# Gate, u, b and d projections of a hybrid encoder layer: pairs of feature tiles as seven block products, with attention moved ahead of them

### Which function is being tuned?

```python
mod = (silu(c) @ w_ada + b_ada)
sh1, sc1, g1, sh2, sc2, g2 = split(mod, 6)
h = ln(x) * (1 + sc1) + sh1
z = h @ w_in
ya = spatial_gating(z[..., OFF_A:OFF_B])   # gelu(u) * (ws @ ln(gelu(v)) + bs), chunks of 128 tokens
yb = multiscale_pool(z[..., OFF_B:OFF_C])  # 4 windows, then a 128x128 mix each, times b_scale
yc = attention(z[..., OFF_C:OFF_D])        # 8 heads, 2 kv heads, head dim 64, within a group
yd = short_conv(z[..., OFF_D:OFF_G])       # bg * conv3(cg * x)
gates = sigmoid(z[..., OFF_G:]).reshape(..., 4, D)
merged = sum over branches i of gates[i] * (y_i @ p_i)
x = ln(ALPHA * x + g1 * (merged @ w_o), ln1_g, ln1_b)
h = ln(x) * (1 + sc2) + sh2
y = expert_choice(h)                       # 16 experts, capacity 2T/16, SwiGLU, D_FF 1024
x = ln(ALPHA * x + g2 * y, ln2_g, ln2_b)
```

### Which lines change?

**Pairs.** The 52 feature tiles become 26 pairs. For a pair, `hT` is cut in two along features and in two along tokens (b11, b12, b21, b22: 4 contraction tiles, 640 tokens each), and the weights of the two feature tiles in two along features. Where eight block products would be plain, seven are made (P1 to P7), of sums of blocks: t1 to t4 of the tokens, made once by DVE; s2, s3, s4 and one in place of the weights, made by DVE for each pair (`weight_sums`, four subtractions or additions of 128x512). The results are put together by ACT (two copies of P1) and DVE (seven additions of 128x640, `summed`).

**Blocks.** A block product is two halves of 320 tokens with 4 contraction tiles. It goes into two of eight PSUM banks (`bank_pair`), so four blocks can be in hand; PE waits for `block_used` before it writes a pair of banks again. The products with p become four blocks of the same form (p11 to p12), laid among the seven.

**Order.** Attention comes right after the front, then gates of C, u, b, gates of A, d, gates of D, mix, gates of B. The 16 chunks of the modulation move from merges B and D into the eight steps with 256 keys, two a step, through three slots. Pooling of b moves from DVE to POOL. The addition of bs and the product with u are laid among the blocks of u. `w_o` is loaded when the seventh block of the last pair is done. There are ten buffers for the last output rows in place of eight.

```diff
+        PLAIN = ("P1", "P2", "P6", "P7", "P4", "P5", "P3")
+        GATED = ("P1", "P2", "P6", "p11", "P7", "P4", "P5", "p21", "P3", "p22", "p12")
+        LATE = PLAIN + ("p11", "p21", "p22", "p12")
...
+            def load_pair(pr):
+                if pr.n >= 2:
+                    sp.wait_ge(block_done, made(pairs[pr.n - 2], "P3"))
+            def load_p(pr):
+                if pr.n:
+                    sp.wait_ge(block_done, max(made(q, "p12") for q in pairs[:pr.n] if q.gate))
+            def load_mod(chunk):
+                if chunk >= MOD_SLOTS:
+                    sp.wait_ge(mod_parts_done, MOD1 + chunk - MOD_SLOTS + 1)
...
-            def product(par, freed, w, count, k_tiles, rhs):
-                if freed is not None:
-                    pe.wait_ge(result_used[par], freed)
-                pe.wait_ge(w[1], count)
-                for lo, n in BLOCKS:
-                    for k in range(k_tiles):
+            def block_product(block, a, b):
+                _, dst, free = block
+                pe.wait_ge(block_used, free)
+                for h in range(2):
+                    for k in range(KH):
+                        last = pe.matmul(dst[:, h, :], a[:, k, :], b[:, k, HN * h:HN * h + HN], start=k == 0, stop=k == KH - 1)
+                last.then_inc(block_done, 1)
...
+            for pr in pairs:
+                if pr is FIRST_OF[1]:
+                    mix()
+                if pr is FIRST_OF[0]:
+                    pe.wait_ge(ya_ready, 8)
+                    pe.wait_ge(spatial_used, TILES)
+                if pr is FIRST_OF[3]:
+                    pe.wait_ge(conv_done, 4)
+                pair(pr)
...
+            def conv_pair(pr, nxt):
...
+                own.did(dve.tensor_tensor(z_conv[:, 1:1 + HT], z_conv[:, 1:1 + HT], flat1, ALU.mult))
+                own.did(dve.tensor_tensor(z_conv[:, 1 + HT:1 + T_PROMPT], flat2[:, 0:mid], flat3[:, 0:mid], ALU.mult))
+                dve.tensor_tensor(z_conv[:, T_PROMPT + 3:T + 3], flat2[:, mid:HT], flat3[:, mid:HT], ALU.mult).then_inc(conv_taken, 1)
+                dve.wait_ge(conv_taken, j + 1)
+                weight_sums(nxt, 1)
...
+                own.did(dve.tensor_scalar(taps[:, 1:n - 1], z_conv[:, 0:n - 2], tap[0], None, ALU.mult))
+                for q in (1, 2):
+                    own.settle()
+                    own.did(dve.scalar_tensor_tensor(out=taps[:, 1:n - 1], ...))
```

More of the change, by code:

```diff
@@ new lines, in build, with next_block @@
+        pairs += gate_pairs(3) + gate_pairs(1)
+        N_PAIRS = len(pairs)
+        late = pairs[-1]
+        y_of = {0: y0, 1: y1, 2: y0, 3: y0}
+        last_in_bank = [-1] * 4
+        blocks = itertools.count()
+        def next_block(banks):
+            bank = min(range(banks), key=lambda i: last_in_bank[i])
+            free, m = last_in_bank[bank] + 1, next(blocks)
+            last_in_bank[bank] = m
+            return m, bank_pair[bank], free
+        PLAIN = ("P1", "P2", "P6", "P7", "P4", "P5", "P3")
@@ new lines, in build @@
+        GATED = ("P1", "P2", "P6", "p11", "P7", "P4", "P5", "p21", "P3", "p22", "p12")
+        LATE = PLAIN + ("p11", "p21", "p22", "p12")
+        P_USE = ("p11", "p21", "p22", "p12")
+        g0 = p0 = m0 = 0
+        for n, pr in enumerate(pairs):
+            if pr.branch == 1 and pr.i == 0:
+                mix_blocks = [next_block(4) for q in range(8)]
+            pr.n, pr.g0, pr.m0 = n, g0, m0
+            pr.order = LATE if pr is late else GATED if pr.gate else PLAIN
+            pr.block = {name: next_block(3 if pr.kind == "u" else 4) for name in pr.order}
+            g0 += 4 if pr.gate or pr.kind == "u" else 0
+            if pr.gate:
+                p0 += 96 if pr.branch == 2 else 32
+                m0 += 4 if pr.branch != 2 else 0
+            pr.p_in = p0
@@ new lines, in _ @@
+            for pr in pairs:
+                nxt = pairs[pr.n + 1] if pr is not late else None
+                if pr.gate:
+                    gate_pair(pr, nxt)
+                elif pr.kind == "u":
+                    u_pair(pr, nxt)
+                elif pr.kind == "cx":
+                    conv_pair(pr, nxt)
+                    if pr.first % 2:
+                        conv_end(pr.first)
+                else:
+                    plain_pair(pr, nxt)
+                    if pr.kind == "bg":
+                        dve.wait_ge(block_used, made(pr, "P3"))
+                        conv_end(pr.first)
@@ L1608, in _ @@
[L1608 to L1612 removed]
+            mod_sum(MOD_CHUNKS - 1)
+            def block_product(block, a, b):
[5 more added lines that the diff above has]
+                last.then_inc(block_done, 1)
@@ new lines, in p_product, with spatial @@
+            def p_product(pr, name, f, t):
+                pe.wait_ge(p_tiles_in, pr.p_in)
+                block_product(pr.block[name], p_tile[f], y_of[pr.branch][:, :, HT * t:HT * t + HT])
+            def spatial(t):
+                if t >= 2:
+                    pe.wait_ge(spatial_used, t - 1)
+                elif not t:
+                    pe.wait_ge(block_used, pairs[4].block["P1"][0])
+                    pe.wait_ge(v_ready, TILES)
+                for g in range(4):
+                    last = pe.matmul(sv_ps[t % 2][:, g, :], vln[:, t, g * P:(g + 1) * P], wsT[:, g, :], start=True, stop=True)
+                last.then_inc(spatial_done, 1)
```

785 lines of the change are left out of this document (428 added, 357 removed).

### What does the profiler show before the change?

One profiled execution on the slowest core, in us unless ns is written; L12 is line 12 of the kernel. 1 busy time (PEld: TensorE's weight loads), 2 busy tenths in 40 slices (PEclk: granted clock), 3 DMA queues, 4 the chain that ended last, 5 costly groups with the idle time before them and its releaser, 6 DMA issues.

```text
span 2815.9 us, 31447 instructions
## 1 busy us (share of the span) xinstructions
PE 2663.2 (95%) x12812; PEld 1696.8 (60%) x12812; DVE 700.8 (25%) x1392; ACT 395.2 (14%) x728; POOL 343.5 (12%) x448
## 2 busy tenths in 40 slices
PE   6999999999999999989989999928999999999993
PEld 3555555555555555546665554417887887887782
DVE  2552230001110101127760116780000000000004
ACT  1321000010000000017760001110000000000003
POOL 1331000000000000004430002201111111111102
PEclk8999999999999999999999999968999999999997
DMA  7001011101121212210004012345778777877864
GB/s 253 27 11 34 23 41 30 33 15 30 30 86 60 71 60 71 71 30 2 1 1 149 28 51 87 117 183 176 240 256 280 252 257 260 272 248 253 273 205 159
DMA packets 216945, 332.72 MB, mean 118 GB/s; under 512 B 7009, under 2 KB 97409, under 8 KB 216881
## 3 DMA queue, kind: packets, MB, share of 16 engines
q1 hardware_dynamic: 208752, 309.62, 31.9%
q0 software_dynamic: 8128, 22.23, 3.1%
HBM read 305.58 MB, written 26.25 MB: 118 GB/s over the span
## 4 chain that ended last, share of the span: by engine, by line
PE 88%; DVE 4%; POOL 3%; ACT 2%; DMA 1%; issue 1%; SPq 0%; POOLq 0%; ACTq 0%; DVEq 0%
PE PS L1490 42%; PE PS L1719 20%; PE PS L1739 8%; PE PS L1462 6%; PE PS L1625 5%; POOL RT L613 3%; PE PS L1732 2%; ACT RT L829 2%; PE PS L1579 1%; DMA R<-in_w_ada_dram 1%; PE PS L1408 1%; PE PS L1696 1%; DVE top_i L1297 0%; DVE RT L1300 0%; DVE RT L1295 0%
## 5 line engine op out<-in xcount | busy, mean ns | idle before, releaser
L1490 PE MATMUL PS<-R,RW 128*128 128x512 f32 (+1 forms) x2496 | 900.5, 522 | 0.5 <-ACT RQ L727 0.5
L1490 PEld LDWEIGHTS PS<-R,RW 128*128 128x128 f32 x2496 | 472.9, 190 | 419.5 <-issue 398.1
L1719 PE MATMUL PS<-RQ,R 128*128 128x160 f32 x3072 | 428.3, 299 | 0.0
L1719 PEld LDWEIGHTS PS<-RQ,R 128*128 128x128 f32 x3072 | 421.5, 190 | 0.0
L613 POOL TENSOR_SCALAR RT<-RT,small 128x1024 f32<-128x1024 f32 (+1 forms) x40 | 98.5, 2462 | 1134.8 <-DVE small L1168 1134.8
L1739 PE MATMUL PS<-R,RQ 128*128 128x512 f32 x512 | 224.0, 595 | 0.0
L1462 PE MATMUL PS<-R,RW 128*128 128x512 f32 (+1 forms) x480 | 177.3, 527 | 3.5 <-ACT RW L719 3.5
L1105 DVE TENSOR_TENSOR RT<-RT,PS 128x1280 f32<-128x1280 f32 x24 | 35.7, 1488 | 575.7 <-PE PS L1490 575.7
L549 POOL TENSOR_TENSOR carried<-half 128x1 f32<-128x1 f32 x155 | 52.2, 337 | 1010.4 <-DVE RQ L1337 552.7
L1330 DVE TENSOR_TENSOR RQ<-RQ,PS 128x160 f32<-128x160 f32 x128 | 41.1, 321 | 517.7 <-ACT RQ L894 517.7
L1739 PEld LDWEIGHTS PS<-R,RQ 128*128 128x128 f32 x512 | 96.0, 190 | 121.4 <-issue 121.4
(11 more groups left out here) (215 smaller groups left out, 1912.9 us busy)
## 6 DMA issues: line engine op xcount, KB each, us to landing
R<-in_e_w_dram SPq DMA_DIRECT2D x80, 2048.0 KB, 10.9
RV<-in_e_w_dram SPq DMA_DIRECT2D x16, 2048.0 KB, 7.8
RW<-in_w_in_dram SPq DMA_DIRECT2D x52, 512.0 KB, 3.8
RT<-in_w_ada_dram SPq DMA_DIRECT2D x16, 1024.0 KB, 5.6
RW<-in_p_all_dram SPq DMA_DIRECT2D x24, 256.0 KB, 2.9
RY<-in_x_dram SPq DMA_DIRECT2D x10, 512.0 KB, 3.5
R<-in_x_dram SPq DMA_DIRECT2D x10, 512.0 KB, 3.5
y_rows<-RW SPq DMA_DIRECT2D x10, 512.0 KB, 2.7
```

The source lines that it names most:

```text
L1490: last = pe.matmul(res[par][:, lo:lo + n], w[0][:, k, :], rhs[:, k, lo:lo + n], start=k == 0, stop=k == k_tiles - 1)
L1719: last = pe.matmul(ab_ps[j % 2][:, m, :], w_half[c][:, k, (j % 4) * P:(j % 4 + 1) * P], xgT[:, k, :], start=k == 0, stop=k == KD - 1)
```

### How fast was the old version?

| | us |
|---|---|
| median of 3 runs | 2815.36 |
| lowest to highest | 2814.68 to 2816.89 |
| profiled execution, its time | 2817.69 |
| span in the profiled execution | 2815.9 |
| PE busy | 2663.2 (95%) |
| DVE busy | 700.8 (25%) |
| ACT busy | 395.2 (14%) |
| POOL busy | 343.5 (12%) |

### Did it help?

Run time went down by 3.8%.

The changed kernel takes **2709.8 us** (median of 4 runs, 2707.9 to 2710.1) against 2815.4 us before (4 runs): a ratio of 0.9623, interval 0.9606 to 0.9639. That is 105.6 us less; 97.7 were forecast. Run again beside other kernels it took 2709.0 us. The profiled execution has a span of 2706.0 us, 109.9 under the span before.

What follows compares the result with a forecast made beforehand. The prediction took PE, busy for 95% of the span, as the bound. Its terms summed to -97.7 us, taking the span from 2815.9 to 2718.2 us and the forecast median to 2718 us; 8-in-10 range 2696 to 2758 us.

Steps and rivals of the forecast that it cites:

- Products and p products: 26 pairs of seven 4.31 us blocks replace 52 products, -109.5 us; 32 products with p become 64 blocks, +0.8 us.
- Chunks in the steps with 256 keys: Chunks moved into these eight steps, priced by 13 remaining loads: 50.3 us for the stage, +28 us, bounds +22 and +55.
- Wait for the convolution: PE's first block of D waits 9.7 us for DVE, then 3.0 us of cold clock: +12.7 us, bounds +6 and +16.
- Chunks out of B and D: Merges B and D lose 16 chunks at 1.65 us each: -26.4 us.
- spatial: Ten groups of matmuls and their waits, 13.6 us, become 9.8 us laid among the blocks of u: -3.8 us.
- Seams: The first pair's token sums and PE's waits at the turn of u to b: +3 us, from 0 to +8.
- Front and entry: Entry to attention: PE's 1.45 us idle before its first scores and a merge's drain go, a wsT copy comes: -1 us.
- Wait ahead of the rows: At the end of the merges, PE's 4.64 us wait shortens because DVE's last addition is 640 wide, not 1280: -1.5 us.
- The fuller gain: Rival, chance 0.14: steps with 256 keys at their lower bound, convolution passes overlapping or PE's restart free, -6 each: 2706 us.
- Half clock in the sample steps: Rival, chance 0.19: PE falls to half clock between loads in the steps with 256 keys, 22 us more: 2740 us.
- Missed hand-overs: Rival, chance 0.05: one load or sum some 2 us late at each of 26 pairs, +52 us: 2770 us.
- exposed hand-overs: Rival, chance 0.03: PE waits for its pair of banks at each of 246 blocks, +295 us: about 3013 us.

Runs made afterwards that it cites:

- The experiment with eight blocks: The changed kernel with P1 of every pair computed twice into the same banks, eight blocks in place of seven: 2820.8 us, ratio to before 1.0019.
- The experiment with three loads: The changed kernel with only three loads of the chunks' weights; the other 13 chunks multiply what is in the slots: 2701.3 us.
- the early chunks: The changed kernel with chunks 0 to 3 in the last four steps with 1024 keys, the other twelve in the steps with 256 keys: 2721.2 us.
- the kernel with 24 more passes: The changed kernel with 24 more DVE passes of 640 columns behind the sum of P7 in each of 15 gate pairs: 2834.6 us, ratio to before 1.0076.

### Why was the prediction right?

*Products and p products, -108.7 forecast, -109.4 measured.* The straight line through the widths 512 and 160 gave 4.31 us a block and the trace 4.307. The experiment with eight blocks shows that this one term is the gain.

*Chunks in the steps with 256 keys, +28 forecast, +24.3 measured.* The mechanism was right: a stream of 13 loads. Mis-sized was the choice between the two limits: I took them to add up in part (50.3 us), and the stage lasted the 46.6 us of the stream alone (46.8 in my sum). The experiment with three loads shows the other limit at 39.7 us; I had 44, since I counted copies that lie beside PE's work. By the sign that I had set, 47 to 53 us up to the last weighted sum, it was 46.3 us, just short.

*Wait for the convolution, +12.7 forecast, 8.87 + 2.54 = 11.4 measured.* Right by its steps; the hops between engines were 0.1 us in place of 0.9 (DVE's own work 8.78 us, PE's wait 8.87), and the cold clock 2.54 in place of 3.0. That the wait could be nearly free elsewhere, I had not said.

*Chunks out of B and D, spatial.* -26.4 cannot be seen by itself in the new trace; it is part of the products' stretch, which the other terms fill to within 1 us. Spatial: 8.9 us now, against 13.4 before (from the first of its matmuls to the next product), -4.5 for -3.8.

*Seams, +3 forecast.* 1088.78 less 1059.5, 8.87, 2.54, 8.9 and 8.6 for the mix leaves 0.4 us. *Front and entry, -1 forecast, -3.8 in the trace*, of which 3.2 are the start, as said above. *Wait ahead of the rows, -1.5 forecast, -1.6 measured*: the addition half as wide, and `w_o` in time.

The 8 us between forecast and median are thus 3.7 us of chunks and 5.5 us among the products (0.7 for the blocks, 1.3 for the convolution, 0.7 for the spatial work, 2.6 for the seams, 0.2 unassigned), less what the spread of the runs hides. All of these errors go the same way, so the number is not a balance of large misses.

*The rivals.* The fuller gain came in part: the chunks' stage ended between its lower bound of +22 and the +28 taken, the convolution's wait not near its low bound. The prediction's lower end of 2696 us counts the convolution's saving twice; 2718 less 6 for the chunks, 6.7 for the wait at its low bound and 3 for the seams is 2702. The measured time lies above both. Half clock in the sample steps did not come: the clock was 1.00 with waits of up to 0.82 us between bursts. The Trainium skill, TensorE: Matmul & The Clock Gate, section "HAM oscillation — how this bites in real kernels", has a PE that waits for DMA between bursts start each of them cold; in its example these waits are some 3 to 5 us long, far longer than here, so this trace does not contradict it and only shows that the shape alone is not enough. In the trace of the early chunks, where the gaps are waits for ACT, one of the three bursts behind gaps of 2.70 us was cold and two were not. Missed hand-overs and exposed hand-overs did not come: two pairs of banks are enough, and one would have cost 332 us.

### What carries over to other kernels?

Where PE is the bound and its stream has no gaps, a matmul that is not made is worth its whole time, and the sums that replace it are free as long as the PSUM banks carry PE through the longest single absence of the engine that empties them: 8.6 us at a time cost nothing at 14 of 15 places, 20.6 us cost some 7.5 us at each of 14 (5.27 us of waiting and 1.9 to 3.0 us of cold clock). Put a wait at the first instruction that needs it, and look in the other engine's list for what stands behind an instruction that waits for you. Work that is moved beside a stage has two limits there, its loads and its matmuls; here the longer one counted, not their sum.

### What did the runs show of the hardware?

**DVE and POOL hold each other up.** In the kernel with 24 more passes, the first gate pair of A lies beside the pooling on POOL. Timelines of DVE and of POOL there:

```profile
849.06 32.47 DVE L1250 TENSOR_TENSOR RT<-RT 128x640 f32<-128x640 f32 x24
```

```profile
849.26 9.22 POOL L677 TENSOR_TENSOR RT<-RT 128x1308 f32<-128x1308 f32 x3
```

The same 24 passes took 32.5 us instead of 20.6, though POOL worked beside only the first 12 of them, and POOL's three additions 3.07 us each, which took 2.37 elsewhere in the changed kernel. The Trainium skill, SBUF — State Buffer, section "SBUF: two separate sides", has a rule for this: a DVE operation with two inputs in SBUF and a GpSimd operation that reads SBUF take one shared port in turn, each for the whole instruction. Single instructions of the same place, asked for in windows of their own, show the turns:

```profile
849.26 2.85 POOL L677 TENSOR_TENSOR RT<-RT 128x1308 f32<-128x1308 f32 x1
849.92 2.87 DVE L1250 TENSOR_TENSOR RT<-RT 128x640 f32<-128x640 f32 x1
852.19 2.82 POOL L677 TENSOR_TENSOR RT<-RT 128x1304 f32<-128x1304 f32 x1
852.83 2.87 DVE L1250 TENSOR_TENSOR RT<-RT 128x640 f32<-128x640 f32 x1
```

A pass of 0.83 us that starts beside an addition ends 0.7 us after the addition does (852.79 behind 852.11, 855.70 behind 855.01). So it runs behind the addition and not beside it, and the trace agrees with the rule of whole instructions; POOL's own times are rough. The prediction had laid pooling beside the gates of A at no cost. In the changed kernel it was none for PE, since DVE has more than half of its time free there; the single subtraction of weights at 837.27 us took 3.18 us instead of 0.69.

**The clock.** PE's cold start cost 2.54 us behind 8.9 us of idling and 1.9 to 3.0 us behind 5.3 us, at 14 places; the granted clock was 0.50 behind the first and 1.00 some five microseconds of work later. With the early chunks it was 1.00 behind the first and the third gap of 2.7 us and 0.57 in the stretch behind the second; in the steps with 256 keys, with gaps of at most 0.82 us, it stayed at 1.00.
